# Three buffers of experts' weights instead of two in the MoE stage, the third in the places of the residual and the normed features

## What was changed

The weights get a third buffer. The tiles XT, hT, Y and the arena become one tile `state` of ten places of 4096 elements; the third buffer lies in places 1 (the normed features hT), 3 (half of Y) and 0 (the residual XT), and the other two buffers take places 5 to 9 and 4, the arena's six. The residual is stored to DRAM before the third expert's last part is loaded, and brought back when TensorE has ended the experts' stage. Experts are dealt to three streams, the loop does three blocks a round, and experts 0, 1 and 2 are loaded without the router's choice. The router's tables get longer and its scratch moves.

```diff
-MAXBLK = 64
+AHEAD = 3
+MAXBLK = 26 * AHEAD
...
-        XT = sb("XT", [P, KT, T])
-        hT = sb("hT", [P, KT, T])
-        Y = sb("Y", [P, 16, T])
+        state = sb("state", [P, 40960])
+        XT, hT, Y = (state[:, o:o + n].rearrange("p (k t) -> p k t", t=T)
+                     for o, n in ((0, 4096), (4096, 4096), (8192, 8192)))
...
-        AR = sb("arena", [P, 24576])
+        AR = state[:, 16384:]
...
+        kept = [nc.dram_tensor(f"residual_{L}", (P, KT, T - lo(L)), F32, kind="Internal").ap() for L in range(DEPTH)]
...
-            uses, odd, mine, of0, of1, late = (wk(1500 + 32 * i, 32) for i in range(6))
+            uses, turn, late = (wk(1500 + 32 * i, 32) for i in range(3))
+            mine = [wk(1600 + 32 * i, 32) for i in range(AHEAD)]
+            ends = [wk(1700 + 32 * i, 32) for i in range(AHEAD)]
...
+            third_of(turn, late)
+            for i in range(AHEAD):
+                dve.scalar_tensor_tensor(mine[i], turn, float(i), nb, ALU.is_equal, ALU.mult)
+            dve.drain()
+            for i in range(AHEAD):
+                dve.tensor_tensor_scan(ends[i], mine[i], mine[i], 0.0, ALU.add, ALU.bypass)
             dve.drain()
...
+            rounds = tf[:, NBT:NBT + 1]
+            dve.tensor_tensor(rounds, ends[0][:, 31:32], ends[1][:, 31:32], ALU.max)
+            for i in range(AHEAD):
+                dve.scalar_tensor_tensor(mine[i], turn, float(i), ends[i], ALU.is_equal, ALU.mult)
+            dve.drain()
+            dve.tensor_tensor(rounds, rounds, ends[2][:, 31:32], ALU.max)
...
+            dve.wait_ge(sig("rows_in_dram"), 16 * (L + 1))
+            cmp_ = Yf[:, 0:NBT * 32].rearrange("p (b e) -> p b e", b=NBT)
...
-        AHEAD = 2
-        ARB = AR[:, :].rearrange("p (g n) -> p g n", n=4096)
-        third = lambda buf, j: ARB[:, (1 + j + 3 * buf) % 6, :]
-        third_at = lambda buf, j: ARB[:, bass.ds(3 * buf + (1 + j) if j < 2 else 3 - 3 * buf, 1), :]\
-            .rearrange("p o n -> p (o n)")
+
+        PLACE = ((5, 6, 7), (8, 9, 4), (1, 3, 0))
+        by_place = state[:, :].rearrange("p (g n) -> p g n", n=4096)
+        third = lambda buf, j: by_place[:, PLACE[buf][j], :]
 
         act_t = scr[:, 2, 0:256]
         hid_t = scr[:, 3, 0:256]
         xrow = lambda h: Yf[:, 512 * h:512 * h + 512]
-        xe = lambda h: Yf[:, 4096 + 512 * h:4608 + 512 * h]
-        yb = lambda h: Yf[:, 6144 + 512 * h:6656 + 512 * h]
+        xe = lambda h: Yf[:, 512 * (3 + h):512 * (4 + h)]
+        yb = lambda h: Yf[:, 512 * (6 + h):512 * (7 + h)] if h < 2 else scr[:, 0, :]
         names = ("w_gate", "w_up", "w_down")
 
         def pairs(e, L):
 
...
             for x in range(AHEAD):
                 if x == 1:
                     sp.wait_ge(sig("out_projected"), 8 * L + 8)
+                if x == 2:
+                    sp.wait_ge(sig("residual_added"), KT * (L + 1))
+                    sp.dma_start(kept[L], XT[:, :, lo(L):]).then_inc(sig("residual_moved"), 16)
+                    sp.wait_ge(sig("router_logits"), L + 1)
+                    sp.wait_ge(sig("rows_in_dram"), 16 * (L + 1))
                 for j, name in enumerate(names):
-                    if x == 1:
-                        sp.wait_ge(lk(f"{name}_loaded", L), 16)
+                    if x >= 1:
+                        sp.wait_ge(lk(f"{name}_loaded", L), 16 * x)
+                    if x == 2 and j == 2:
+                        sp.wait_ge(sig("residual_moved"), 32 * L + 16)
                     sp.dma_start(halves(third(x, j)), rows_of_expert(a["moe_" + name][L][x:x + 1, :, :]))\
                       .then_inc(lk(f"{name}_loaded", L), 16)
 
         def sync_moe(sp, L):
             sp.wait_ge(sig("experts_listed"), L + 1)
-            n = sp.value_load(listed[0:1, 3 * E:3 * E + 1], min_val=1, max_val=E - AHEAD)
+            n = sp.value_load(listed[0:1, 5 * E:5 * E + 1], min_val=1, max_val=E - AHEAD)
             with sp.Fori(0, n) as i:
-                e = sp.value_load(listed[0:1, bass.ds(i + AHEAD, 1)], min_val=0, max_val=E - 1)
-                first = sp.value_load(listed[0:1, bass.ds(i + (E + AHEAD), 1)], min_val=0, max_val=MAXBLK - 1)
-                buf = sp.value_load(listed[0:1, bass.ds(i + (2 * E + AHEAD), 1)], min_val=0, max_val=1)
+                at = lambda c, lo_, hi: sp.value_load(listed[0:1, bass.ds(i + (E * c + AHEAD), 1)], min_val=lo_,
+                                                      max_val=hi)
+                e, first = at(0, 0, E - 1), at(1, 0, MAXBLK - 1)
+                places = [at(2 + j, 0, 9) for j in range(3)]
                 for j, name in enumerate(names):
 
                     sp.wait_ge(lk(f"{name}_loaded", L), 16 * i + 16 * AHEAD)
-                    sp.sem_inc(sig("sync_steps"), 1)
+                    sp.sem_inc(sig("steps"), 1)
                     if j < 2:
                         sp.wait_ge(lk("gate_up", L), 2 * first + (1 + j))
                     else:
                         sp.wait_ge(lk("down", L), first + 1)
-                    sp.sem_inc(sig("sync_steps"), 1)
+                    sp.sem_inc(sig("steps"), 1)
                     src = a["moe_" + name][L][bass.ds(e, 1), :, :]
-                    sp.dma_start(halves(third_at(buf, j)), rows_of_expert(src)).then_inc(lk(f"{name}_loaded", L), 16)
+                    dst = by_place[:, bass.ds(places[j], 1), :].rearrange("p o n -> p (o n)")
+                    sp.dma_start(halves(dst), rows_of_expert(src)).then_inc(lk(f"{name}_loaded", L), 16)
+
+            for name in names:
+                sp.wait_ge(lk(f"{name}_loaded", L), 16 * n + 16 * AHEAD)
+                sp.sem_inc(sig("steps"), 1)
...
-                for h in range(2):
-                    b = 2 * i + h
-                    loads = pe.value_load(tab[0:1, bass.ds(2 * i + h, 1)], min_val=16, max_val=16 * E)
+                for h in range(AHEAD):
+                    b = AHEAD * i + h
+                    loads = pe.value_load(tab[0:1, bass.ds(AHEAD * i + h, 1)], min_val=16, max_val=16 * E)
...
+            act.wait_ge(sig("experts_listed"), L + 1)
...
-            for b in range(3):
-                if b == 2:
-                    pool.wait_ge(lk("rows_turned", L), 1)
-                gather(slice(b, b + 1), b % 2)
+            for b in range(AHEAD):
+                gather(slice(b, b + 1), b)
+
+            pool.wait_ge(sig("experts_listed"), L + 1)
+            pool.sem_inc(sig("steps"), 1)
+            pool.dma_start(yb(2)[0:1, :], hrows[L][0:1, :]).then_inc(lk("output_2_written", L), 16)
             with pool.Fori(0, n) as i:
-                for h in range(2):
-                    b = 2 * i + h
-                    pool.wait_ge(lk("rows_turned", L), b + 2)
-                    pool.sem_inc(sig("pool_steps"), 1)
-                    gather(bass.ds(b + 3, 1), 1 - h)
-                    pool.wait_ge(lk("output_copied", L), b + 3)
-                    pool.sem_inc(sig("pool_steps"), 1)
+                for h in range(AHEAD):
+                    b = AHEAD * i + h
+                    pool.wait_ge(lk("rows_turned", L), b + 1)
+                    pool.sem_inc(sig("steps"), 1)
+                    gather(bass.ds(b + AHEAD, 1), h)
...
+            dve.wait_ge(sig("residual_moved"), 32 * L + 32)
...
-                if L + 1 < DEPTH:
-                    sp.wait_ge(sig("tensor_ended_stage"), met(L, "experts"))
+                sp.wait_ge(sig("tensor_ended_stage"), met(L, "experts"))
+                sp.dma_start(XT[:, :, lo(L):], kept[L]).then_inc(sig("residual_moved"), 16)
```

More of the change, by code:

```diff
@@ L86, in shape_constants @@
     s, t = p[:, None], p[None, :]
[L87 to L92, removed]
+    add("mask_f", np.where(s <= t, 0.0, NEG))
+    add("mask_b", np.where(s >= t, 0.0, NEG))
     tt = np.arange(SEG).astype(f8)
@@ L173, in backbone @@
         tab = sb("tab", [P, NBT + 1], I32)
-        listed = sb("listed", [P, 3 * E + 1], I32)
+        listed = sb("listed", [P, 5 * E + 1], I32)
         gidx = sb("gidx", [P, NBT], I32)
         sidx = sb("sidx", [P, NBT], I32)
-        gi = sb("gi", [P, 2], I32)
-        si = sb("si", [P, 2], I32)
+        gi = sb("gi", [P, AHEAD], I32)
+        si = sb("si", [P, AHEAD], I32)
         pend = sb("pend", [P, 4, 32])
@@ L1574, in first_hot, with third_of @@
                 dve.tensor_tensor(hot, eq, mi.to_broadcast([P, n4, n]), ALU.is_equal)
+                dve.drain()
+            def third_of(out, val):
+                dve.tensor_scalar(out, val, 1.0 / 3, -1.0 / 3, ALU.mult, ALU.add)
+                dve.drain()
+                dve.tensor_scalar(out, out, 12582912.0, None, ALU.add)
+                dve.drain()
+                dve.tensor_scalar(out, out, -12582912.0, None, ALU.add)
+                dve.drain()
+                dve.scalar_tensor_tensor(out, out, -3.0, val, ALU.mult, ALU.add)
                 dve.drain()
@@ L1649, in vector_router @@
             dve.drain()
-            dve.tensor_tensor_scan(mine, uses, uses, 0.0, ALU.add, ALU.bypass)
```

(102 more changed lines are left out.)

45 lines of the change are left out of this document (18 added, 27 removed).

## The computation

```python
def hier_moe(h, w_group, b_group, w_router, b_router, w_gate, w_up, w_down):
    ...
    top_v, top_i = lax.top_k(e_in, MOE_TOP_K)
    gates = p_grp * jax.nn.softmax(top_v, axis=-1)
    e_flat = (grp[:, None] * MOE_EXPERTS_PER_GROUP + top_i).reshape(-1)
    ...
    def expert_block(args):
        xblk, e = args
        return (jax.nn.silu(xblk @ w_gate[e]) * (xblk @ w_up[e])) @ w_down[e]
    ...
# D_MODEL 1024, EXPERT_HIDDEN 512, 32 experts; then: stream = stream + modulation * hier_moe(...)
```

## The kernel as it stood

| what | value |
|---|---|
| time, median of 3 | 3052.05 us (3041.75 to 3056.85) |
| the profiled execution: time, span | 3050.28 us, 3048.2 us |
| TensorE busy | 2574.8 us (84%) |
| experts' gate and up matmuls, line 1847 | 497.8 us, x4352; 106.0 us idle ahead of them |
| experts' down matmuls, line 1862 | 251.7 us, x1088, 16 a block: 68 blocks |
| line 1862 up to 1780 us, from 2560 us on | x612 and x482, those on the edges of windows counted twice: 38 and 30 blocks |
| loads of experts | 59 of each of three parts, 2048 KB each, 15.1 us from issue to landing |
| experts' stage | first layer from 1239 to 1764.8 us, last layer to about 3006 us |

### One profiled run, no edit

The page is one execution under the profiler, slowest core; times in us unless marked ns, Lnnn a source line. Parts: engine busy times, 40 slices in busy tenths (PEclk is TensorE's granted clock), DMA queues, the critical chain, the costliest instruction groups (busy, mean ns, idle before and its releaser), DMA issues. The chain is left out here.

```text
span 3048.2 us, 33409 instructions
## 1 busy us (share of the span) xinstructions
PE 2574.8 (84%) x12303; PEld 1516.6 (50%) x12304; DVE 689.6 (23%) x1584; ACT 591.8 (19%) x1226; POOL 222.8 (7%) x369
## 2 busy tenths in 40 slices
PE   7988989889999994777898959788789984877775
PEld 3554455445444443444454535646568872444443
DVE  1233341542110014200000032433331114000002
ACT  3232201453000002111111122320251010111111
POOL 5000000000000000111111200000000001111111
PEclk9989999799999996899999979999999996999997
DMA  8101102012555432699989632211113463999991
GB/s 255 61 28 49 41 1 82 1 42 83 192 214 194 166 138 110 271 419 420 404 352 391 247 111 69 63 55 42 42 42 110 152 264 125 420 418 414 412 410 50
DMA packets 186392, 561.04 MB, mean 184 GB/s; under 512 B 24058, under 2 KB 129080, under 8 KB 133824
## 3 DMA queue, kind: packets, MB, share of 16 engines
q1 hardware_dynamic: 170816, 536.04, 45.9%
q0 software_dynamic: 14656, 20.68, 2.0%
q10 hardware_dynamic: 832, 3.15, 0.3%
HBM read 562.40 MB, written 22.02 MB: 192 GB/s over the span
## 5 line engine op out<-in xcount | busy, mean ns | idle before, releaser
L1847 PE MATMUL banks<-arena,Y 128*64 128x256 f32 x4352 | 497.8, 384 | 106.0 <-DMA arena<-in_moe_w_gate_dram 56.0
L1847 PEld LDWEIGHTS banks<-arena,Y 128*64 128x64 f32 x4352 | 326.4, 138 | 300.0 <-issue 107.6
L560 PE MATMUL banks<-hT,arena 128*128 128x512 f32 (+1 forms) x1216 | 449.4, 526 | 26.0 <-ACTq L358 12.9
L560 PEld LDWEIGHTS banks<-hT,arena 128*128 128x128 f32 x1216 | 234.9, 195 | 227.1 <-issue 202.2
L1451 PE MATMUL banks<-hT,arena 128*128 128x512 f32 (+1 forms) x1024 | 337.0, 487 | 0.4 <-ACTq L358 0.4
L1451 PEld LDWEIGHTS banks<-hT,arena 128*128 128x128 f32 x1024 | 193.4, 190 | 140.7 <-issue 127.6
L1862 PE MATMUL banks<-arena,scr 128*64 128x512 f32 x1088 | 251.7, 604 | 8.8 <-ACT scr L1881 8.5
L1451 PE MATMUL banks<-Y,arena 128*128 128x512 f32 (+1 forms) x512 | 170.3, 486 | 0.0
L1892 DVE TENSOR_TENSOR scr<-scr,banks 128x256 f32<-128x256 f32 x68 | 28.6, 421 | 542.2 <-PE banks L1847 542.2
L1862 PEld LDWEIGHTS banks<-arena,scr 128*64 128x64 f32 x1088 | 78.9, 138 | 134.4 <-issue 114.4
L1451 PEld LDWEIGHTS banks<-Y,arena 128*128 128x128 f32 x512 | 97.3, 190 | 67.8 <-issue 61.2
(11 more groups left out here) (343 smaller groups left out, 2483.8 us busy)
## 6 DMA issues: line engine op xcount, KB each, us to landing
arena<-in_moe_w_gate_dram SPq DMA_DIRECT2D x59, 2048.0 KB, 15.1
arena<-in_moe_w_up_dram SPq DMA_DIRECT2D x59, 2048.0 KB, 15.2
arena<-in_moe_w_down_dram SPq DMA_DIRECT2D x59, 2048.0 KB, 15.1
arena<-in_w_in_dram SPq DMA_DIRECT2D x76, 1024.0 KB, 5.2
arena<-in_w_ada_dram SPq DMA_DIRECT2D x48, 1024.0 KB, 6.2
arena<-in_w_branch_dram SPq DMA_DIRECT2D x32, 512.0 KB, 3.4
arena<-in_w_out_dram SPq DMA_DIRECT2D x8, 1024.0 KB, 4.9
arena<-moe_outputs POOLq DMA_DIRECT2D x6, 1024.0 KB, 7.1
```

The source lines that it names most:

```text
L560: last = pe.matmul(bank[:, t["t0"]:], w, hT[:, k, t["t0"]:], start=(k == 0), stop=(k == KT - 1))
L1847: last = pe.matmul(ps[2 + j][BLK * q:BLK * q + BLK, 0:256], x, third(h, j)[:, 512 * k + 256 * q:512 * k + 256 * q + 256], start=(k == 0), ...
```

## A guess before measuring

Weights, 15.2 us an expert, were taken to set the pace where experts have one block each. Last layer +21, first layer -14, router and residual +13 sum to +20, with slack about +16: 3,068 us, between 3,036 and 3,098.

## On the chip

Run time stayed within half a per cent, up by 0.45%.

| | median us | ratio to before, 95% interval |
|---|---|---|
| before (20 runs) | 3054.88 | |
| after (20 runs, 3059.28 to 3077.1) | 3067.34 | 1.0045 [1.0033, 1.0057] |

The kernel became 12.5 us slower, 0.4%. The profiled executions differ by 15.8 us (3048.2 and 3064.0 us; single executions of one kernel spread over some 20 us), and the whole difference can be laid out along the program. The marks are instructions that both traces have: the first matmul that ranks the chosen experts (line 1525), the first gate matmul, VectorE's last copy of an output, and the scales of the next layer (line 444).

The account below looks back on a forecast made before the run.

Parts of the forecast that it names:

- within half a per cent: Whole kernel: time within half a per cent of before, chance 0.33, beside faster 0.2 and slower 0.47.
- The last layer, forecast +21 us: Last layer's experts' stage: 33 blocks in eleven rounds; -15 for the early load plus 3 x 12.07 us gives +21 us.
- one more expert is loaded while the router works, worth about 15 us: Each layer where weights set the pace: a third expert loads while queues are nearly empty, saving one load, about 15 us.
- The first layer, forecast -14 us and 4 more of slack: First layer's experts' stage: +12 for one more block, -26 saved, so -14; some slack takes the total from +20 to about +16.
- I expect 39 blocks: First layer: 38 blocks, 35 or 36 of them real, become 39 when dealt to three streams, costing +12 us.
- -26 for head start, weights and rows: First layer: saving from the early load and shorter waits, 26 us; a third buffer should take about half the weight waits.
- the case of 36 blocks: First layer: extra blocks fall evenly over the streams, 36 us less, partly lost to weights then awaited; kernel about 3,040 us.
- The case of 42 blocks: First layer: 42 blocks instead of the expected 39, putting the kernel near 3,098 us.
- about half was forecast: First layer: TensorE waits 21.2 + 18.3 us for weights; a third buffer should take about half.
- Router and residual, forecast +13 us: Router and combination: longer tables, 3 us a layer, and the residual brought back before gathered rows, about 5 and 2 us.

## Review

### Why the prediction was right, and where it went wrong

**The time.** Forecast: slower, 3,068 us. Measured: 3067.34 us against 3054.88 us. The direction and the size came out, but in part by luck: several terms of the sum did not come out, and they cancelled. The forecast also gave 0.33 to "within half a per cent", where the ratio, 1.0045, lies, and more, 0.47, to "slower".

**Main cause.** The last layer runs eleven rounds of three blocks (one of each stream), 33 blocks, where it ran 30. Four blocks of 12.06 us follow the last block that waits for weights, where two followed, and the experts' stage there takes 466.9 us instead of 444.7. With the one small second block left out, and so ten rounds, the kernel after took 3037.2 us instead of 3067.3, and the stage 432.2 us. These 22.2 us and 15.4 us more in the router and the combination outweigh the 23.7 us that the first layer's stage gained.

**The last layer, forecast +21 us, measured +22.2 us.** The 33 blocks were forecast rightly, from outputs of 264 KB and 4 KB at the end of the old trace. The step "one more expert is loaded while the router works, worth about 15 us" failed there. The kernel works the experts that it loads ahead even when they have no tokens, and expert 2 has none in the last layer: 29 experts instead of 28. The head start was spent on it: the last wait for weights came 404.8 us into the stage, 406.8 before. In its place one dummy block fewer stands at the end, since with 29 experts the last one begins one block later in the same 33. With a used expert ahead the last wait did come 15 us sooner, five blocks followed, and the stage was only 3.0 us shorter. So the forecast took off 15 us for the head start and added three blocks, 36 us; the trace has 2 us off and two blocks, 24 us, more. Both give 21 to 22.

**The first layer, forecast -14 us and 4 more of slack, measured -23.7 us.** The step "I expect 39 blocks" failed: the extra blocks fell evenly and 12 rounds were enough, 36 blocks, two fewer than before instead of one more. By the 12.07 us of a block that is -24 us, against +12 forecast; this is arithmetic, no run changed the blocks of this layer alone. The step "-26 for head start, weights and rows" failed the other way, and the sum didn't say how the 26 was made up. Waits for weights did fall, from 39.5 to 11.7 us, but in part only because TensorE was now held up elsewhere: waits for gathered rows rose from 8.8 to 31.9 us, which the forecast had falling. TensorE's idle time in the stage so fell by 9.0 us only (72.7 to 63.7), and its busy time per block rose from 11.92 to 12.18 us with the granted clock at 0.96 instead of 0.98, 9 us over 36 blocks. In place of the 26 us this term gave nothing. The forecast had named the case of 36 blocks as the way to be wrong and put it at about 3,040 us. The case came and the time didn't: three blocks fewer than forecast are 36 us less, and the missing 26 us took most of that back. (The case of 42 blocks, put at 3,098 us, would be 3,104 by the forecast's own 12.07 us a block.)

**Why the rows came late.** GpSimd drains before each of its two indirect DMAs of a block, and the drain lasts until the indirect DMA before has landed, 6.8 us with full queues. That makes 15 us a block, just what an expert's weights take with two buffers. Once weights run ahead, GpSimd is the slowest. With one drain a block instead of two and nothing else changed, waits for rows vanished and the stage took 475.2 us instead of 502.0. Waits for weights were then 27.5 us, against 44.3 in the kernel before with the same edit: 16.8 us less, where about half was forecast. The Trainium skill, Perfetto Trace Analysis, DMA Instruction - SWDGE (GPSIMD), says that the end shown for such a DMA is that of descriptor generation and not of the data: the trace agrees, with 1.04 us on the engine and 6.8 us to landing, and whoever adds up GpSimd's busy time (87 us in a stage of 502) sees no bottleneck at all.

**Router and residual, forecast +13 us, measured +15.4 us.** Ahead of the experts 6 us were forecast and 9.9 measured (4.7 + 5.2), so the router was sized too small; behind them 7 were forecast and 5.5 measured (3.4 + 2.1). Ahead of the experts the tables cost 1.6 us in the first layer; another 3.1 us is the list of experts, 15.5 us of VectorE's time behind the tables instead of 12.2: all engines meet before the first block, so the list is on the path. Behind, the residual comes back just ahead of the gathered outputs. In the first layer these then land in 11.2 us instead of 8.1. In the last layer their issue follows the last scatter's by 5.5 us instead of 3.6.

**What stays open.** It is open why the granted clock of the first stage was 0.96 after and 0.98 before. The time that it cost lies in the down matmuls, 4.00 us a block instead of 3.74, while the gate and up ones took 7.20 instead of 7.27: the down matmuls now stand right behind the waits for rows. Behind one such wait, of 2.67 us, they took 5.92 us instead of 3.65, with the granted clock at 0.50 (1.2 GHz) from 1399.6 to 1403.6 us; behind another, of 2.00 us at 1430 us, they took 3.65 us at 1.00, and what tells the two apart was not found. With one drain a block the stage's clock was 0.98 again. Without scatters the first stage of the kernel before was another 13 us shorter than with one drain. Of these, 4.0 us are TensorE's busy time, at a clock of 1.00 against 0.99, and 7.4 us are waits for weights (36.9 against 44.3 us); whether the scatters' packets made the weights later was not told apart. The cost of the drain in the last layer is hardly visible, 466.9 us and 468.9 us with one drain, as weights set the pace there.

### What to carry to other kernels

A deeper buffer pays only down to the next-slowest pace: write beside the load time of a block what every other engine needs for one, its waits included, before counting the gain. Work dealt in rounds to n streams costs n times the longest stream, and what is loaded before the choice is known must be work that is needed: recount the rounds for the real data with the new n. A drain ahead of an indirect DMA is worth moving in front of a pair of them; here that one edit, alone, gave the old kernel 0.5%.

### What the runs showed of the hardware

- A drain on GpSimd waits for the landing of the indirect DMA issued before it: copy to issue took 6.0 to 6.8 us (kernel after, 1320 to 1420 us) when one had just gone out and 0.86 us when the last was 11 to 12 us old, with the queues equally full (about 420 GB/s), and 1.74 us when one had just gone out into empty queues, where it lands in 2.1 to 2.2 us; a scatter without a drain went out 4.6 us after a gather that lands in 6.9 us.
- With idle queues an indirect DMA that moves next to nothing lands in 2.1 us and a full block's scatter, 0.26 MB, in 2.8 us; beside weight loads at 419 GB/s the median is 6.8 us. The Trainium skill, DMA: Bandwidth & Descriptors, Anatomy of one DMA - SWDGE (gpsimd) path, puts the fixed part of one such DMA at about 2.0 us; the traced 2.1 us, of gathers that move next to nothing, agrees, and some 4 us, 6.8 against 2.8, are the price of company.
- Untouched code in the last layer's mixing took 722.6 to 732.2 us in the eight profiled executions of all kernels here, at granted clocks of 0.95 down to 0.93. A stage's 8 us can come from there, so single executions are compared stage by stage with the clock beside them.
